# Eight of the twelve gate chunks of each layer as seven half-size products

### Which function is being tuned?

```python
proj = jnp.einsum('bsd,de->bse', h, w_in[l])       # its last 3072 columns are gl
z = jnp.einsum('bsnc,ncd->bsnd', ys, w_branch[l])  # three branches, 512 -> 1024
gates = jax.nn.sigmoid(gl + b_gate[l]).reshape(B, S, N_BRANCH, D_MODEL)
merged = jnp.sum(gates * z, axis=2)
mix = jnp.einsum('bsd,de->bse', merged, w_out[l])
```

### Which lines change?

Groups 0 and 1 stay as they were. In the last four groups of each layer a gate chunk is computed as seven products (a Strassen-like scheme over two halves of output columns, contraction and tokens), each with 12 matmuls of 256 columns. GpSimd forms four differences of the tokens' operand and four sums of each weight chunk. Operands pass through a ring of eight slots of 128x512 in `whi` and `wlo`. ScalarE sets four partial results aside per chunk, VectorE puts each gate together from four quarters. The issue of `weight_sums` is spread over the groups, the loads of the gains come at the end of the merge, and the loops over groups are unrolled.

```diff
+GATE_OPS = [(0, "a11"), (1, "s1"), (2, "a12"), (3, "a22"), (4, "s2"), (5, "s4"), (6, "s3")]
+GROUP_OPS, GROUPS = 18, 4
+PLAIN = 6
+PARTS = 15 * GROUPS
...
+                t1h, t1l, t2h, t2l, t4h, t4l = (sb(n, 2 * T, F32R, u) for n in ("t1h", "t1l", "t2h", "t2l", "t4h", "t4l"))
...
+            at = 4 * ((FIRST[f"merge{l}"] + PLAIN) % 2) + o
+            return bufs[at // 4 % 2][:, at % 4 * T:(at % 4 + 1) * T]
+        def op_free(l, o):
+            if o < 8:
+                return w_used, FIRST[f"merge{l}"] + PLAIN - 1 + o // 4
+            return op_used(l, o - 8)
+        def op_next(o):
+            return o + 8 if o + 8 < GROUP_OPS * GROUPS else None
+        def weight_block(cc, m, kh):
+            return wraw[cc % 2][:, :].rearrange("p (k m n) -> p k m n", k=KT, m=2)[:, 4 * kh:4 * kh + 4, m]
+        def by_k(ap):
+            return ap.rearrange("p (k n) -> p k n", k=4)
+        def op_source(l, o):
+            cc, _, chunk, pos = op_place(l, o)
+            if chunk == 2:
+                return by_k(wraw[cc % 2][:, pos * T:(pos + 1) * T])
+            if pos in (0, 2, 3):
+                return weight_block(cc, *{0: (0, 0), 2: (0, 1), 3: (1, 1)}[pos])
+            return by_k(gain[:, 0:T] if pos in (1, 5) else gain[:, T:2 * T])
+            return [bank(4 * ((q + 1) % 2) + i)[:, 0:WIN] for i in range(4)]
+        p1, p5, p4, u2 = (gain[:, 2 * T + i * WIN:2 * T + (i + 1) * WIN] for i in range(4))
+        def h_block(buf, kh, th):
+            return by_k(buf[:, 4 * kh * T:4 * (kh + 1) * T])[:, :, th * WIN:(th + 1) * WIN]
+        def raw_block(i):
+            return by_k(mg[:, 2 * i * T:2 * (i + 1) * T])
...
+                def difference(i, k1, t1, k0, t0):
+                    raw = raw_block(i)
+                    ch.link(gp.tensor_tensor(raw, h_block(hh, k1, t1).bitcast(F32), h_block(hh, k0, t0).bitcast(F32), ALU.subtract))
+                    ch.link(gp.tensor_tensor(raw, raw, h_block(hl, k1, t1).bitcast(F32), ALU.add))
+                    gp.tensor_tensor(raw, raw, h_block(hl, k0, t0).bitcast(F32), ALU.subtract).then_inc(t_sum, 1)
+                def rest_of(kh, th, done):
+                    raw = raw_block(2)
+                    pool.wait_ge(t_lo, 4 * l + done)
+                    ch.link(gp.tensor_tensor(raw, h_block(hh, kh, th).bitcast(F32), raw, ALU.subtract))
+                    gp.tensor_tensor(raw, raw, h_block(hl, kh, th).bitcast(F32), ALU.add).then_inc(t_sum, 1)
+                difference(2, 0, 1, 0, 0)
+                rest_of(1, 1, 1)
+                rest_of(1, 0, 2)
+                difference(3, 1, 1, 0, 1)
+                weight_sums(l, 0)
+                for i in range(2 * GROUPS):
+                    e = GROUP_OPS * (i // 2) + 7 * (i % 2)
+                    before = e - 7 if i % 2 else e - 11
+                    cc, n = op_place(l, e)[0], 8 * GROUPS * l + 4 * i
+                    s1, s2 = by_k(gain[:, 0:T]), by_k(gain[:, T:2 * T])
+                    pool.wait_ge(w_loaded[cc % 2], (cc // 2 + 1) * 16)
+                    if i:
+                        pool.wait_ge(*op_low(l, before + 5))
+                    gp.tensor_tensor(s1, weight_block(cc, 1, 0), weight_block(cc, 1, 1), ALU.add).then_inc(g_sum, 1)
+                    pool.wait_ge(g_sum, n + 1)
+                    gp.tensor_tensor(s2, s1, weight_block(cc, 0, 0), ALU.subtract).then_inc(g_sum, 1)
+                    pool.wait_ge(g_sum, n + 2)
+                    pool.wait_ge(*op_low(l, e + 1))
+                    gp.tensor_tensor(s1, weight_block(cc, 0, 1), s2, ALU.subtract).then_inc(g_sum, 1)
+                    pool.wait_ge(g_sum, n + 3)
+                    pool.wait_ge(*op_low(l, e + 4))
+                    gp.tensor_tensor(s2, weight_block(cc, 0, 0), weight_block(cc, 1, 0), ALU.subtract).then_inc(g_sum, 1)
+                    if i in (3, 5, 7):
+                        weight_sums(l, (i - 1) // 2)
+                pool.wait_ge(drained, 2 + DRAINS[f"merge{l}"] + 17)
                 gains(2 * l)
-                weight_sums(l)
...
+                def op_hi(o, l=l):
+                    if o is None:
+                        return
+                    cc, gi, chunk, pos = op_place(l, o)
+                    act.wait_ge(*op_free(l, o))
+                    if chunk < 2 and pos in (1, 4, 5, 6):
+                        act.wait_ge(g_sum, 8 * GROUPS * l + 8 * gi + 4 * chunk + {1: 1, 4: 2, 5: 3, 6: 4}[pos])
+                    else:
+                        act.wait_ge(w_loaded[cc % 2], (cc // 2 + 1) * 16)
+                    sc.activation(by_k(op_slot(whi, l, o)), op_source(l, o), ACT.Copy).then_inc(op_high(l, o)[0], 1)
+                def t_high(raw, dst):
+                    sc.activation(dst, raw_block(raw), ACT.Copy).then_inc(t_hi, 1)
+                def set_aside(dst, src, o, l=l):
+                    act.wait_ge(*op_used(l, o))
+                    sc.activation(dst, src, ACT.Copy).then_inc(x_copied, 1)
+                hi(c)
+                gate(0, 0, 0)
+                act.wait_ge(t_sum, 4 * l + 1)
+                t_high(2, by_k(t1h[:, :]))
+                hi(c + 1)
+                gate(0, 0, 1)
+                act.wait_ge(t_sum, 4 * l + 2)
+                t_high(2, by_k(t2h[:, :]))
+                hi(c + 2)
+                act.wait_ge(t_sum, 4 * l + 3)
+                t_high(2, by_k(t4h[:, :]))
+                hi(c + 3)
+                gate(0, 1, 0)
+                for o in range(4):
+                gate(0, 1, 1)
+                act.wait_ge(t_sum, 4 * l + 4)
+                t_high(3, h_block(hh, 0, 1))
+                for o in range(4, 8):
+                    op_hi(o)
+                for gi in range(GROUPS):
+                    n, g = divmod(gi + 2, 2)
                     for j in range(2):
-                        gate(2, g, j)
-                        if g == 1 and j == 0:
+                        e = GROUP_OPS * gi + 7 * j
+                        xx, yy, _, ww = quadrants(3 * gi + PLAIN + j)
+                        set_aside(p1, xx, e)
+                        op_hi(op_next(e))
+                        set_aside(p5, yy, e + 1)
+                        for o in range(e + 1, e + 3):
+                            op_hi(op_next(o))
+                        set_aside(p4, ww, e + 3)
+                        op_hi(op_next(e + 3))
+                        set_aside(u2, xx, e + 4)
+                        for o in range(e + 4, e + 7):
+                            op_hi(op_next(o))
+                        if (gi, j) == (GROUPS - 1, 1):
+                            hi(c + 16)
+                    for o in range(GROUP_OPS * gi + 14, GROUP_OPS * (gi + 1)):
+                        op_hi(op_next(o))
...
+                def gate(g, j, l=l, c=c):
+                    dve.wait_ge(w_used, c + 3 * g + j + 1)
...
+                def op_lo(o, l=l):
+                    if o is None:
+                        return
+                    dve.wait_ge(*op_high(l, o))
+                    v.tensor_tensor(by_k(op_slot(wlo, l, o)), op_source(l, o), by_k(op_slot(whi, l, o)).bitcast(F32),
+                                    ALU.subtract).then_inc(op_low(l, o)[0], 1)
+                def t_low(i, raw, dsth, dstl, l=l):
+                    dve.wait_ge(t_hi, 4 * l + i)
+                    v.tensor_tensor(dstl, raw_block(raw), dsth.bitcast(F32), ALU.subtract).then_inc(t_lo, 1)
+                def quarter_out(n, g, j, m, th, src, other, l=l):
+                    return v.scalar_tensor_tensor(
+                        out=tile(gates, 2 * j + m)[:, th * WIN:(th + 1) * WIN], in0=src,
+                        scalar=col("b_gate", 8 * n + 24 * l + 4 * g + 2 * j + m), in1=other, op0=ALU.add, op1=ALU.add)
...
-                        for j in range(2):
+                lo(c)
+                gate(0, 0)
+                t_low(1, 2, by_k(t1h[:, :]), by_k(t1l[:, :]))
+                lo(c + 1)
+                gate(0, 1)
...
+                t_low(4, 3, h_block(hh, 0, 1), h_block(hl, 0, 1))
+                dve.wait_ge(t_lo, 4 * l + 4)
+                weighted_sum(0, 1)
+                for o in range(4, 8):
+                    op_lo(o)
+                for gi in range(GROUPS):
+                    n, g = divmod(gi + 2, 2)
+                    for j in range(2):
+                        e, i = GROUP_OPS * gi + 7 * j, 8 * GROUPS * l + 8 * gi + 4 * j
+                        xx, yy, zz, _ = quadrants(3 * gi + PLAIN + j)
+                        for o in range(e, e + 3):
+                            op_lo(op_next(o))
+                        dve.wait_ge(x_copied, i + 1)
+                        dve.wait_ge(*op_used(l, e + 2))
+                        quarter_out(n, g, j, 0, 0, zz, p1)
+                        for o in range(e + 3, e + 6):
+                            op_lo(op_next(o))
+                        quarter_out(n, g, j, 0, 1, yy, u2)
+                        dve.wait_ge(*op_used(l, e + 6))
+                        quarter_out(n, g, j, 1, 1, xx, p5)
```

(172 more changed lines are left out.)

### Where does the old version spend its time?

The page is one execution under the profiler, slowest core; times in us unless marked ns, Lnnn a source line. Parts: engine busy times, 40 slices in busy tenths (PEclk is TensorE's granted clock), DMA queues, the critical chain, the costliest instruction groups (busy, mean ns, idle before and its releaser), DMA issues.

```text
span 3086.1 us, 41574 instructions
## 1 busy us (share of the span) xinstructions
PE 3055.7 (99%) x16571; PEld 2508.3 (81%) x16571; DVE 1797.3 (58%) x2460; ACT 1262.2 (41%) x1788; POOL 173.3 (6%) x227
## 2 busy tenths in 40 slices
PE   8999999999999999999999999999999999999999
PEld 7767888888887688888888678888888888888887
DVE  3673446557755634655578866557743333465576
ACT  3563234335544622433365254336521221343355
POOL 2030000000021200000001100000000000000000
PEclk9999999999999999999999999999999999999999
DMA  6206853224542188232253147987423323332244
GB/s 181 66 28 224 193 143 110 95 95 143 167 93 79 60 252 194 96 109 95 95 191 110 56 170 198 298 192 219 150 91 109 110 82 110 103 109 95 95 136 157
DMA packets 298859, 408.96 MB, mean 133 GB/s; under 512 B 19925, under 2 KB 211453, under 8 KB 298461
## 3 DMA queue, kind: packets, MB, share of 16 engines
q1 hardware_dynamic: 251164, 306.75, 30.5%
q0 software_dynamic: 47552, 100.21, 13.7%
HBM read 400.54 MB, written 90.18 MB: 159 GB/s over the span
## 4 chain that ended last, share of the span: by engine, by line
PE 88%; DVE 8%; ACT 2%; DMA 2%; issue 1%; DVEq 0%; SPq 0%; ACTq 0%
PE ps L1980 20%; PE ps L1982 19%; PE ps L1981 19%; PE ps L2130 4%; PE ps L2131 4%; PE ps L2132 4%; PE ps L2082 2%; PE ps L2084 2%; PE ps L2083 2%; DMA t_wraw<-in_w_in_dram 2%; DVE t_wlo L1289 1%; PE ps L2191 1%; DVE t_vb L1809 1%; PE ps L2564 1%; PE ps L2562 1%; PE ps L2563 1%
## 5 line engine op out<-in xcount | busy, mean ns | idle before, releaser
L1980 PE MATMUL ps<-t_hh,t_whi 128*128 128x512 f32 (+1 forms) x2720 | 1014.9, 373 | 7.0 <-DVE t_hl L1376 4.2
L1982 PE MATMUL ps<-t_hh,t_wlo 128*128 128x512 f32 (+1 forms) x2720 | 1005.0, 369 | 0.0
L1981 PE MATMUL ps<-t_hl,t_whi 128*128 128x512 f32 (+1 forms) x2720 | 1005.0, 369 | 0.0
L1289 DVE TENSOR_TENSOR t_wlo<-t_wraw,t_whi 128x2048 fp32r<-128x2048 f32 x198 | 453.8, 2292 | 790.2 <-ACT t_whi L819 790.2
L819 ACT ACTIVATE t_whi<-t_wraw 128x2048 fp32r<-128x2048 f32 x198 | 379.4, 1916 | 1045.3 <-PE ps L1982 819.7
L1980 PEld LDWEIGHTS ps<-t_hh,t_whi 128*128 128x128 f32 x2720 | 513.3, 189 | 109.5 <-issue 21.1
L1981 PEld LDWEIGHTS ps<-t_hl,t_whi 128*128 128x128 f32 x2720 | 513.5, 189 | 86.8 <-issue 2.4
L1982 PEld LDWEIGHTS ps<-t_hh,t_wlo 128*128 128x128 f32 x2720 | 513.4, 189 | 86.9
L2130 PE MATMUL ps<-t_whi,t_ah 128*128 128x512 f32 x528 | 206.0, 390 | 0.0
L2132 PE MATMUL ps<-t_whi,t_al 128*128 128x512 f32 x528 | 205.5, 389 | 0.0
L2131 PE MATMUL ps<-t_wlo,t_ah 128*128 128x512 f32 x528 | 205.4, 389 | 0.0
(11 more groups left out here) (326 smaller groups left out, 4013.4 us busy)
## 6 DMA issues: line engine op xcount, KB each, us to landing
t_wraw<-in_w_in_dram SPq DMA_DIRECT2D x46, 1024.0 KB, 7.2
t_wraw<-in_w_up_dram SPq DMA_DIRECT2D x44, 1024.0 KB, 5.0
t_wraw<-in_ffn_w_in_dram SPq DMA_DIRECT2D x44, 1024.0 KB, 5.8
t_wraw<-sum_T SPq DMA_DIRECT2D x80, 512.0 KB, 4.2
sum_T<-in_w_down_dram POOLq DMA_DIRECT2D x12, 2560.0 KB, 31.8
sum_T<-in_ffn_w_out_dram POOLq DMA_DIRECT2D x12, 2560.0 KB, 30.9
sum_T<-sum_T POOLq DMA_DIRECT2D x8, 2560.0 KB, 20.3
t_wraw<-in_w_down_dram SPq DMA_DIRECT2D x34, 512.0 KB, 3.6
```

The source lines that it names most:

```text
L1289: v.tensor_tensor(wlo[slot][:, :], wraw[slot][:, :], whi[slot][:, :].bitcast(F32), ALU.subtract).then_inc(w_lo, 1)
L1980: te.matmul(out, wh, xh, start=first, stop=False)
L1981: te.matmul(out, wh, xl, start=False, stop=False)
L1982: return te.matmul(out, wl, xh, start=False, stop=last)
```

### How long did it take before?

| what | value |
|---|---|
| time, median of 3 (lowest to highest) | 3092.98 us (3089.04 to 3094.21) |
| time of the profiled execution, its span | 3087.93 us, 3086.1 us |
| granted TensorE clock | 0.998 |
| TensorE busy, whole span | 99% |
| 262 to 437.5 us (16 chunks of layer 0's merge): PE, DVE, ACT, POOL busy | 174.73, 71.56, 46.77, 6.76 us |
| the same stretch, share of the DMA engines, traffic | 0.79, 213 GB/s |
| rounding 128x512, ACT (L842) and DVE (L1304), mean | 626 ns, 688 ns |
| rounding 128x2048, ACT (L819) and DVE (L1289), mean | 1916 ns, 2292 ns |
| ACT copy of 128x512 out of PSUM (L942), mean | 600 ns |
| DVE gate out of PSUM 128x512 (L1735), each | 743 ns |

### What was predicted before the run?

TensorE was taken to bound the merge, busy 174.73 of 175.5 us. Savings of 14 us against 27 us of late loads and 4 us at the start gave +17 us, about 3110 us, range 3080 to 3128.

### Faster or slower?

The kernel now needs 2.4% more time.

The changed kernel takes 3165.58 us (median of four runs, 3162.36 to 3168.8) against 3091.01 us in the same series: ratio 1.024, 95% interval 1.0222 to 1.0259, slower by 75 us. The first fence has lines of its page (parts 1, 2, 4 and 5).

The account below looks back on a forecast made before the run.

Parts of the forecast that it names:

- A gate chunk should go from 10.9 to 10.1 us: TensorE in the merge: 84 matmul steps of 0.120 us replace 48 of 0.227 us, saving 0.8 us a chunk.
- The 13 us: TensorE's total saving in the merges: 0.8 us for each of 16 gate chunks.
- The 1 us that unrolled loops were to give on top: Unrolled loops over groups may give 1 us more, beside the 13 us from gate chunks.
- At the start of the split part 1 to 5 us a layer should be lost: Roundings and gate (0,1)'s drain queue behind GpSimd's three first-difference passes, about 3.9 us each; 4 us in the sum.
- At each of three passages between split groups: Next group's first gate load lands late, ScalarE holds TensorE's copy: up to 7 us each, 4 to 5 average, 27 in all.
- The sum: Whole program: -14 + 27 + 4 = +17 us, about 3110 us; slower by over 0.2% given 0.68.
- The strongest way to the other side: Sums' DMAs spread thinner, passage loads land in 5 to 7 us, GpSimd passes under 3 us: 3081 us; faster by over 0.2%: 0.23.

### Why the prediction had the right sign and a quarter of the size

The main cause: with the change, weight loads that land late under the weight sums' DMA traffic stop TensorE. With all weight sums issued behind the merge, loads landed in 5.1 us in the median instead of 12.7, TensorE's idle time in layer 0's merge went from 34.4 to 7.0 us, and the program from 3165.6 to 3105.1 us: 60 of the 75 us. That edit takes away GpSimd's 30 us wait at an issue too; with this wait removed alone and the traffic kept, the kernel took 3172.0 us, so the traffic alone is enough for the whole loss. The kernel before bore landings of 13.1 us in the median with 0.8 us idle in the merge, as its two 1 MB buffers gave each load the time of a whole other chunk (10.9 us) and more; with the sums moved away its loads landed in 4.9 us, and it was no faster (3094.6 us).

- A gate chunk should go from 10.9 to 10.1 us. This was right. In the changed kernel 47 steps from 309.59 to 315.22 us take 5.63 us, 0.120 each. The 13 us are there, and are lost again. The 1 us that unrolled loops were to give on top was not measured alone.
- At the start of the split part 1 to 5 us a layer should be lost, from GpSimd's first difference; the sum took 4 us for both layers. This was right for each layer, and a little small in the sum: 2.55 us idle in each layer and 1.5 us of low clock in layer 0, 6.6 us. GpSimd's passes took 2.4, 4.3 and 2.4 us where 3.9 each was estimated.
- At each of three passages between split groups TensorE should wait up to 7 us for a late load, 4 to 5 on average, 27 us in all. This is the step that failed: these 27 us were the whole price of late loads in the sum, and measured were 64 us of idle time behind the start, and 84 with the low clock. The mechanism was as told: a load is issued late, ScalarE waits for it in program order, and the copy behind it holds TensorE. Two things in the term were wrong. Its bound of 7 us came from a landing of 13.1 us, a median; one load landed after 19.4 us, and that stretch alone was 14.4 us. And it counted the passages only. Of the 31.9 us idle behind the start in layer 0 the three passages have 18.2 (none, 16.7 and 1.6 us, of which 2.3 come from GpSimd's wait) where 13.5 was taken, and 13.6 us came at places that were not counted: 9.8 at two stops where the load of a branch chunk was late, 2.8 behind ScalarE's queue in the last group, and 1.0 in small ones.
- The sum had no term for the clock. Behind the stops after the start TensorE ran at a granted clock of about 0.5 for a few us each, and this cost about 10 us a layer, 20 in all.
- The profile of the kernel before held one sign that was passed over: GpSimd stood 30 us at the issue of the second accumulation, harmless there as only further weight sums came behind it. In the changed kernel it stands 30.4 us with the sums of weight chunks behind it. Removing it alone gave nothing (3172.0 us), and moving ScalarE's copy ahead of the rounding alone gave nothing (3166.5 us); both together gave 3157.3 us. The wait is held at several places: by ScalarE's order, by VectorE's drain behind the next chunk's roundings, and by GpSimd.
- The strongest way to the other side was 3081 us, if loads land in 5 to 7 us. Loads did land in 5.1 us in the merge with the sums behind it, and the time was 3105 us. Moving the sums costs 4 us in the kernel before (3094.6 us); the other 10 come with the split. In layer 0's merge its small waits (7.0 us) and low clock (1.5) outweigh the 6.4 us saved: the merge ended at 440.1 us, 3.7 us later than with whole products and the sums moved. So even with the traffic out of the merge the change did not pay there; about 4 us of the waits and the clock are the stall at the start, so without that stall it would have been near level. About as much again came in each out product, where the moved sums made a load late: ScalarE waited 12.5 us for it, and TensorE stopped 2.5 us (0.8 with whole products) with 1.7 us of low clock behind. What makes the rest, in the FFN, was not tried.

### What carries over to other kernels?

A saving of 7% on the bound engine must be set against how long each buffer's load may take before and after; read the landing at its worst in that stretch, not at its median, and follow what each in-order engine has queued behind the wait. Price an idle stretch of TensorE with the low clock that follows it: here 64 us of stops cost 20 us more. Where several engines hold the same wait, freeing one of them can show nothing, as it did twice here; remove the late event itself.

### What did the runs show of the hardware?

Two streams share the DMA engines at a high price for the small one: a 1 MB load took 5.1 us in the median alone and 12.7 us (up to 25.7) while GpSimd's 2.5 MB copies and accumulations ran. The DMA engines were not full all that time: through the stop of 14.4 us their share was 0.79, at 174 GB/s, and the load landed after 19.4 us. In the kernel before, moving the same traffic away took the median landing from 13.1 to 4.9 us. The Trainium skill, "DMA: Bandwidth & Descriptors", section "Queues, rings and completion order", says that each engine takes turns between queues a packet at a time; by that rule a load on its own queue still slows down, and the trace agrees.

An accumulating DMA issued by GpSimd behind another one held GpSimd 30.4 us, about as long as the first took to land (31.0 us in the median of the four such accumulations of the changed kernel). In the kernel before it was 30.2 us.

In the stop of 14.4 us that began at 369.5 us the clock was granted at 0.50 from about 372 us on, the lower of its two levels (1.2 of 2.4 GHz), and 1.00 came back near 389 us, 5 us after the matmuls had started. The Trainium skill, "TensorE: Matmul & The Clock Gate", section "What's actually happening", says that a gate passes a part of the pulses by how busy TensorE has recently been; the trace agrees.

GpSimd's elementwise passes over 128x1024 float32 took 2.4 us or 3.4 to 4.3 us, for the same operation on tiles of the same shape. In layer 0 the six of 2.4 us all began while VectorE ran no pass with both inputs in SBUF, the on-chip memory of the tiles, and the four longer ones all began while it did; VectorE's own roundings of 128x2048 took 3.4 to 4.0 us beside them and 2.3 us alone. That is a coincidence in the trace; no run tried it.
